# The delta rule's norm sums and roots in the first level of an inverse, and bonus and factors ahead of four convolutions

**Trace summary.** One profiled execution on the slowest core, in us unless ns is written; L12 is line 12 of the kernel. 1 busy time (PEld: TensorE's weight loads), 2 busy tenths in 40 slices (PEclk: granted clock), 3 DMA queues, 4 the chain that ended last, 5 costly groups with the idle time before them and its releaser, 6 DMA issues. The chain is left out here.

```text
span 1060.0 us, 16759 instructions
## 1 busy us (share of the span) xinstructions
PE 977.8 (92%) x7121; PEld 862.8 (81%) x7121; DVE 581.3 (55%) x880; ACT 470.0 (44%) x686; POOL 68.4 (6%) x79
## 2 busy tenths in 40 slices
PE   3899999999998987999999699998889889999998
PEld 3889987887767867999988598687688769999887
DVE  3576444454455754555554467637774655566443
ACT  4553434446544335444333555244443434544332
POOL 0000000020000410000000020001253000000000
PEclk9999999999999998999999889999989898999999
DMA  8974552243227533455453432223000044445441
GB/s 318 174 293 160 197 200 80 81 148 111 100 80 266 207 117 123 159 209 189 166 218 117 159 142 80 80 80 142 20 2 3 2 159 147 172 173 221 162 159 40
DMA packets 12793, 149.85 MB, mean 141 GB/s; under 512 B 1632, under 2 KB 1760, under 8 KB 4016
## 3 DMA queue, kind: packets, MB, share of 16 engines
q1 hardware_dynamic: 10224, 139.12, 35.6%
q0 software_dynamic: 1264, 5.24, 2.9%
q10 hardware_dynamic: 1232, 4.42, 1.1%
HBM read 144.59 MB, written 4.19 MB: 140 GB/s over the span
## 5 line engine op out<-in xcount | busy, mean ns | idle before, releaser
L1879 DVE TENSOR_TENSOR W_LOW<-weights,W_HIGH 128x2048 fp32r<-128x2048 f32 (+1 forms) x105 | 239.9, 2285 | 249.0 <-ACT W_HIGH L1395 249.0
L1395 ACT ACTIVATE W_HIGH<-weights 128x2048 fp32r<-128x2048 f32 (+1 forms) x105 | 199.7, 1901 | 305.6 <-PE bank L590 305.6
L590 PE MATMUL bank<-OVER_HT,W_HIGH 128*128 128x256 f32 x608 | 172.1, 283 | 2.1 <-DVE OVER_HN L1892 2.1
L590 PE MATMUL bank<-OVER_HN,W_HIGH 128*128 128x256 f32 x608 | 171.8, 283 | 0.0
L590 PE MATMUL bank<-OVER_HT,W_LOW 128*128 128x256 f32 x608 | 171.6, 282 | 0.0
L590 PEld LDWEIGHTS bank<-OVER_HT,W_HIGH 128*128 128x128 f32 x608 | 116.2, 191 | 2.9 <-issue 2.9
L590 PEld LDWEIGHTS bank<-OVER_HN,W_HIGH 128*128 128x128 f32 x608 | 116.1, 191 | 0.0
L590 PEld LDWEIGHTS bank<-OVER_HT,W_LOW 128*128 128x128 f32 x608 | 116.1, 191 | 0.0
L590 PE MATMUL bank<-W_HIGH,HID_HIGH 128*128 128x512 f32 x216 | 84.0, 389 | 0.0
L590 PE MATMUL bank<-W_LOW,HID_HIGH 128*128 128x512 f32 x216 | 84.0, 389 | 0.0
L590 PE MATMUL bank<-W_HIGH,HID_LOW 128*128 128x512 f32 x216 | 84.0, 389 | 0.0
(11 more groups left out here) (434 smaller groups left out, 1873.1 us busy)
## 6 DMA issues: line engine op xcount, KB each, us to landing
weights<-weights_dram SPq DMA_DIRECT2D x63, 2048.0 KB, 7.9
bias_rows_dram<-ARENA POOLq DMA_DIRECT2D x1, 3072.0 KB, 39.2
BIAS<-params_dram ACTq DMA_DIRECT2D x1, 1997.0 KB, 11.4
weights<-weights_dram SPq DMA_DIRECT2D x1, 1664.0 KB, 6.8
weights<-weights_dram SPq DMA_DIRECT2D x1, 1584.0 KB, 7.1
weights<-weights_dram SPq DMA_DIRECT2D x1, 1536.0 KB, 7.5
X<-x_dram ACTq DMA_DIRECT2D x1, 1024.0 KB, 9.4
HT<-bias_rows_dram POOLq DMA_DIRECT2D x1, 1024.0 KB, 7.4
```

Of the source, the lines that this page charges most:

```text
L590: ins = pe.matmul(o, left[a][k], right[b][k], start=(first and k == 0 and a + b == 0), stop=(last and k == n - 1 and a == 1))
L1395: act.activation(piece_parts(k)[0], piece_source(k), ACT.Copy).then_inc(sem("pieces_high"), 1)
L1879: dve.tensor_tensor(low, piece_source(k), high.bitcast(F32), ALU.subtract)\
```

**Old kernel.**

| | before |
|---|---|
| time, median of 3 | 1066.18 us |
| the profiled execution's own time | 1062.11 us |
| its span | 1060.0 us |
| granted TensorE clock, mean | 0.966 |
| TensorE matmul busy | 977.8 us (92%) |
| VectorE busy | 581.3 us (55%) |
| ScalarE busy | 470.0 us (44%) |
| GpSimd busy | 68.4 us (6%) |

**Task.**

```python
# RWKV-7
kk = _l2norm(k * hp(k_k))                       # kk_ss, kk_r
k = k * (1.0 + (a - 1.0) * hp(k_a))
# ... scan over r, decay, k, v, kk, kk * a ...
bonus = jnp.sum(r * k * r_k.astype(f32), axis=-1, keepdims=True) * v    # "bonus"
# gated delta rule: q, k, v are first put through a causal convolution of 4 taps and silu
def _l2norm(x, eps=1e-6):                       # on the delta rule's q and k: g_ss, gq_r, gk_r
    xf = x.astype(jnp.float32)
    return xf * lax.rsqrt(jnp.sum(xf * xf, axis=-1, keepdims=True) + eps)
```

**Change tried.** The fill `g_ss` moves from behind the bonus fills into the first level of RWKV's inverse, with its two sums on TensorE, its root on ScalarE and its reciprocal on VectorE. The banks of the fills between the two places shift by one. On VectorE the two bonus products and the product that forms the factors (`rw_factors`) move from behind convolutions 12 to 15 to ahead of them.

```diff
-              + [("kk_ss",), ("kk_r", 0), ("kk_r", 1), ("bonus", 0), ("bonus", 1), ("g_ss",)]
+              + [("kk_ss",), ("kk_r", 0), ("kk_r", 1), ("bonus", 0), ("bonus", 1)]
...
-BETWEEN = {("rw", 1): [("av", 0), ("av", 1)], ...
+BETWEEN = {("rw", 1): [("g_ss",), ("av", 0), ("av", 1)], ...
...                                                   # TensorE
             head_sums([("bonus", 0), ("bonus", 1)], T3, "rw_squares", 2)
-            pe.wait_ge(sem("gdn_squares"), 2)
-            o = open_fill(("g_ss",))
-            row_sums(o[:, 0:P], GSQ[0])
-            close_fill(row_sums(o[:, P:2 * P], GSQ[1]))
             pe.wait_ge(sem("rw_factors"), 1)
...
                 if lv == 1:
+                    pe.wait_ge(sem("gdn_squares"), 2)
+                    o = open_fill(("g_ss",))
+                    row_sums(o[:, 0:P], GSQ[0])
+                    close_fill(row_sums(o[:, P:2 * P], GSQ[1]))
                     removed_values()
...                                                   # ScalarE
-            row_roots(("g_ss",), GROWS, 2 * P, 1.0, 0)
             take_fill(("b_T",), BTk, 384)
...
                 if lv == 1:
+                    row_roots(("g_ss",), GROWS, 2 * P, 1.0, 0)
                     for c in range(2):
                         take_fill(("av", c), RR[:, c, :], 384, -1.0)
...                                                   # VectorE
             convs(8, 12)
-            convs(12, 16)
-
             for name, a, b in ((("bonus", 0), 0, 2), (("bonus", 1), 2, 3)):
                 o = fill_arrived(dve, name)
                 fill_out(dve.tensor_tensor(flat(BON[:, a:b, :]), o[:, 0:(b - a) * S], flat(V3[:, a:b, :]), ALU.mult),
                          name)
             dve.wait_ge(sem("decay_exp"), 3)
             dve.tensor_tensor(A3[:, :, :], A3[:, :, :], E3[:, :, :], ALU.mult).then_inc(sem("rw_factors"), 1)
+            convs(12, 16)
             conv_taps(16)
...
-            wait_fill_out(dve, ("g_ss",))
-            dve.reciprocal(GROWS, GROWS).then_inc(sem("norm_rows"), 1)
...
                 if lv == 1:
+                    wait_fill_out(dve, ("g_ss",))
+                    dve.reciprocal(GROWS, GROWS).then_inc(sem("norm_rows"), 1)
                     wait_fill_out(dve, ("rw_g", 0))
```

More of the change, by code:

```diff
@@ L169 @@
 PLACES = sorted((matrix(c, h), c, h) for c in range(2) for h in range(RH))
-BETWEEN = {("rw", 1): [("av", 0), ("av", 1)], ("rw", 2): [("gq_r", 0), ("gq_r", 1)], ("rw", 3): [("gk_r", 0), ("gk_r", 1)],
+BETWEEN = {("rw", 1): [("g_ss",), ("av", 0), ("av", 1)], ("rw", 2): [("gq_r", 0), ("gq_r", 1)], ("rw", 3): [("gk_r", 0), ("gk_r", 1)],
            ("rw", 4): [("decay", g) for g in range(3)], ("rw", 5): [("beta", 0), ("beta", 1)],
```

**After the run.** The edit cost 0.68% of the run time.

| | before | after |
|---|---|---|
| time, median | 1066.69 us (1062.81 to 1071.75, 14 runs) | 1074.12 us (1069.43 to 1078.16, 14 runs) |
| ratio to before | | 1.0068 (1.0049 to 1.0087) |
| the profiled execution's own time | 1062.11 us | 1071.32 us |
| its span | 1060.0 us | 1069.2 us |
| granted TensorE clock, mean | 0.966 | 0.958 |

The account below looks back on a forecast made before the run. TensorE is busiest overall (92%), but here it waits on a path through VectorE and ScalarE. The terms +7.2 - 1.7 + 2.3 = +7.8 us take 1066.2 to 1074 us, range 1069 to 1079.

Parts of the forecast that it names:

- VectorE's wait: On VectorE ahead of convolution 12: idle from about 731.6 to 737 for the bonus sums, so it begins 7.2 us later.
- The root off ScalarE's path: On ScalarE ahead of the transposes' copies: moving the norms' table load and root away saves about 1.7 us.
- The root in the first level: In the inverse's first level: sums, load, root and reciprocal delay the first update by 2.0 to 3.0 us.
- The sum at the first update: Ahead of the inverse: +7.2 - 1.7 + 2.3 = +7.8 us, which nothing overtakes.
- The rival ending: Bonus sums ready for VectorE: convolution 12 loses some 2 us, the root's 1.7 us pays, time about 1066 us.

**Why the prediction was right, and where a step of it missed.**

The forecast was 1074 us in a range of 1069 to 1079, and 1074.12 us was measured, 0.68% slower. The main cause was foreseen and is shown: in its new order VectorE asks for the bonus sums before TensorE has formed them, stands idle for 5.77 us, and begins convolution 12 7.15 us later, with everything that follows it. One step of the sum missed, and another was undone by something that the forecast did not hold. That the total came out so near is in part luck, since the two nearly cancel.

**VectorE's wait, forecast +7.2 us: right, and the main cause.** The prediction said that VectorE would come to the bonus products at 731.6 while TensorE has their sums only behind its last projection, and would so begin convolution 12 some 7.2 us later. Counted from the start of those projections it began 7.15 us later, with 5.77 us of idle time and about 1.8 us of products in between. With VectorE's new order alone, the norms left in place, the kernel was 6.1 us slower (3.6 to 8.5), of the whole change's 7.3 (5.2 to 9.3). With the whole change but the bonus sums put ahead of the last three projection jobs, the idle time was gone, convolution 12 began only 1.31 us later than before, and the kernel stood at 0.7 us above before (-1.7 to 3.3). Where the products stood before, VectorE did them while ScalarE squared and staged.

**The root off ScalarE's path, forecast -1.7 us: right at its place, then lost.** The norms' root, moved away, no longer delayed ScalarE's copies of the transposes: they began 37.02 us after the projections' start, against 38.82 with VectorE's new order alone, 1.80 us earlier. But the transposes still to be done and the products `by_b` and `by_k`, which TensorE forms behind them and which the inverse and its masks need, then ran slower. From the copies' start to `by_b` 2.55 us passed instead of 2.22, and from `by_b` to the first mask that VectorE lays on `by_k` 8.00 instead of 6.53. In the kernel before, the norms' sums had stood just ahead and had taken the half-clock time on themselves: 3.20 us at a granted clock of 0.50, with `by_b` behind them at 1.00. Without them `by_b` starts at 0.50, and the first mask comes at 47.57 us, exactly as with VectorE's order alone. The norms' move alone measured 1.0002 (0.9977 to 1.0026) of the time before. Of eight kernels profiled, the six without those sums ahead of the transposes took 7.97 to 8.98 us from `by_b` to the first mask, the two with them 6.53; the slower groups of products are the ones at the low clock. Why TensorE's other work doesn't stand in for the sums is open: in the changed kernel with 104 unused transposes in TensorE's idle time, which ran at a granted clock of 1.00, the clock still fell as `by_b` began. Nor do the sums ward the low clock off for good: with VectorE's order alone, where they are kept, it came back in the first level of the inverse (0.50 from 771 to 773), and the first update was 0.71 us later than with the whole change.

**The root in the first level, forecast +2.3 us (2.0 to 3.0): wrong, it was 0.** This is the step that failed. The prediction had the sums, the table load with the root, the reciprocal and VectorE's next three products follow one after the other. But ScalarE's table load (1.28 us) began at 764.55, right behind its copies and 1.2 us before the sums ended at 765.78, and the root was done at 766.3, while VectorE was still at its masks (to 766.4). Only the reciprocal (1.73 us) was left, and VectorE had 1.46 us of idle time there before. From the end of the masks to the first update 2.75 us passed, and 2.78 before. The sums themselves took 1.75 us at full clock, less than the 2.2 to 3.2 us of the forecast.

The sum at the first update was forecast at +7.8 us and measured at +7.13: the level's 2.3 us that did not come and the 1.8 us that the slower transposes and `by_b` added nearly cancel. The profiled execution loses another 2.5 us behind the first update. Part of that is the same products at half clock for longer: from 37.5 to 87.5 us behind the first update the mean granted clock is 0.87, and was 0.93 in the kernel before. With one profile on each side I can't say how much of it belongs to the change. The rival ending, in which the bonus sums are ready when VectorE asks and the time stays near 1066 us, is what the kernel with early bonus sums ran: 1069.26 us beside 1067.41 of before on the same chip, no measurable difference.

The Trainium skill, "ScalarE: Activation LUTs", section "What ACT_TABLE_LOAD costs", puts a switch at about 1283 ns of load and about 1380 ns of drain. The load agrees: it took 1283 ns each time in both kernels. No drain shows here: the load began 0.01 us after the last tanh ended in the kernel before (745.30 to 745.31), and taking load and root away moved the copies by 1.80 us, which is little more than the load and the root themselves (1.28 and 0.47 us).

**What to carry to other kernels.**

Before work is moved ahead on one engine, look up when its input is produced on the other: the place in the producer's own order decides, and here it turned two products that had cost next to nothing into 5.8 us of idle time and a start of the next convolutions 7 us later. Put the producer's work forward with it: with the six products of the bonus sums ahead of three projection jobs, no measurable loss was left. Work off the critical path may still do something: while the norms' small sums ran at half clock, `by_b` behind them ran at full clock, and without them it did not. So look at the granted clock of the stage behind before counting the removal of such work as a gain.

**What was not expected of the hardware.**

- In the changed kernel TensorE stood idle from 740.4 and its granted clock went to 0.50 at about 744.4. With 104 back-to-back 128 x 128 transposes in that place the clock stayed at 1.00 as long as they ran, 11.5 us. The Trainium skill, "TensorE: Matmul & The Clock Gate", section "Part 4: PE-mode transpose", says that the full clock doesn't engage for transposes since they don't count as busy in the same way; for holding the full clock these runs show otherwise, and the measurement decides. No run here begins a long stretch of transposes at half clock. With the norms' move alone, 16 of them began so at 745.76, with short gaps, and the clock was still at 0.50 when `by_b` followed at 750.96.
- The clock fell inside `by_b` in both kernels in which unused transposes had kept it at 1.00 until shortly before (42 with the norms' move alone, 104 with the whole change), with no idle gap above 1.7 us ahead of it, while in the kernel before it held through `by_b` behind gaps of 1.0 us.
- The load of the root's table began 1.2 us before the sums were done in the first level of the changed kernel. For the root of RWKV's norms, in the kernel before, it began only behind the sums (706.83, the sums having ended at 706.75), though ScalarE stood idle; in the same kernel's third load it again began before them (819.84, the sums ending at 820.15). The program has one more wait, for GpSimd, directly ahead of RWKV's root, and not ahead of the other two. Whether that makes the difference was not tried.
